# Relative bias shifted by predicated copies instead of through DRAM, with part of the early weight loads issued by ACT

**Profiler page.** One profiled execution on the slowest core, in us unless ns is written; L12 is line 12 of the kernel. 1 busy time (PEld: TensorE's weight loads), 2 busy tenths in 40 slices (PEclk: granted clock), 3 DMA queues, 4 the chain that ended last, 5 costly groups with the idle time before them and its releaser, 6 DMA issues.

```text
span 309.6 us, 3426 instructions; the slowest of 8 cores (304.1 to 309.6 us)
## 1 busy us (share of the span) xinstructions
PE 247.2 (80%) x1342; PEld 163.2 (53%) x1342; DVE 126.7 (41%) x154; ACT 112.8 (36%) x165; POOL 96.5 (31%) x41
## 2 busy tenths in 40 slices
PE   0899000889979999999989999998799987675674
PEld 0535000455438888888867774652466645443432
DVE  0500002127295999999959983031211110100001
ACT  1201000246668877787759701035311110120002
POOL 1000000001383999999959990000000000000000
PEclk9999755699999999999999999999999999999979
DMA  7999999910029999999999999999999999999991
GB/s 182 312 312 345 336 340 346 331 62 0 1 90 309 319 343 330 313 335 344 350 339 346 347 345 305 349 343 315 328 335 344 348 337 351 337 322 339 278 355 38
DMA packets 14315, 90.59 MB, mean 293 GB/s; under 512 B 1646, under 2 KB 2286, under 8 KB 4060
## 3 DMA queue, kind: packets, MB, share of 16 engines
q1 hardware_dynamic: 13440, 89.69, 86.5%
q10 hardware_dynamic: 860, 0.68, 0.9%
HBM read 90.01 MB, written 0.35 MB: 292 GB/s over the span
## 4 chain that ended last, share of the span: by engine, by line
PE 38%; DMA 34%; DVE 20%; ACT 3%; ACTq 2%; issue 1%
DVE w_lo L560 14%; DMA late<-in_w_gu 11%; DMA raw<-in_w_dn 10%; PE banks L818 9%; DMA work<-bias_scratch 9%; PE banks L783 5%; PE banks L791 5%; PE banks L774 3%; PE banks L762 3%; PE banks L840 2%; DMA bias_scratch<-work 2%; DMA tabs<-in_tabs 2%; PE banks L809 2%; PE banks L850 2%; ACT w_hi L382 2%; DVE work L689 1%
## 5 line engine op out<-in xcount | busy, mean ns | idle before, releaser
L553 POOL TENSOR_TENSOR w_lo<-raw,w_hi 128x640 fp32r<-128x640 f32 x33 | 95.1, 2918 | 89.0 <-ACT w_hi L382 89.0
L560 DVE TENSOR_TENSOR w_lo<-raw,w_hi 128x1408 fp32r<-128x1408 f32 x33 | 77.2, 2372 | 11.7 <-ACT w_hi L382 11.6
L382 ACT ACTIVATE w_hi<-raw 128x2048 fp32r<-128x2048 f32 x33 | 62.5, 1914 | 7.1 <-PE banks L791 5.0
L783 PE MATMUL banks<-late,x_own 128*64 128x256 f32 x208 | 24.2, 382 | 4.0 <-DMA late<-in_w_gu 3.2
L791 PE MATMUL banks<-w_hi,x_hi 128*128 128x512 f32 x88 | 24.6, 401 | 0.9 <-ACT x_hi L458 0.9
L791 PE MATMUL banks<-w_hi,x_lo 128*128 128x512 f32 x88 | 23.6, 390 | 0.0
L791 PE MATMUL banks<-w_lo,x_hi 128*128 128x512 f32 x88 | 23.6, 390 | 0.0
L783 PE MATMUL banks<-raw,x_own 128*64 128x256 f32 x176 | 20.8, 383 | 2.5 <-DMA raw<-in_w_gu 2.5
L762 PE MATMUL banks<-late,xg 128*128 128x512 f32 (+1 forms) x48 | 21.7, 604 | 0.3 <-DMA late<-in_w_in 0.3
L783 PEld LDWEIGHTS banks<-late,x_own 128*64 128x64 f32 x208 | 14.9, 137 | 11.4 <-issue 2.8
L875 PE MATMUL banks<-tabs,z 128*128 128x128 f32 x2 | 0.7, 434 | 24.8 <-DVE z L644 24.8
(11 more groups left out here) (174 smaller groups left out, 288.3 us busy)
## 6 DMA issues: line engine op xcount, KB each, us to landing
raw<-in_w_gu SPq DMA_DIRECT2D x31, 1024.0 KB, 32.3
late<-in_w_gu SPq DMA_DIRECT2D x13, 1024.0 KB, 31.4
raw<-in_w_dn SPq DMA_DIRECT2D x11, 1024.0 KB, 15.1
late<-in_w_dn SPq DMA_DIRECT2D x7, 1024.0 KB, 33.2
late<-in_w_in SPq DMA_DIRECT2D x5, 1024.0 KB, 16.0
raw<-in_w_o SPq DMA_DIRECT2D x5, 1024.0 KB, 12.9
raw<-in_w_in SPq DMA_DIRECT2D x5, 1024.0 KB, 11.8
late<-in_w_o SPq DMA_DIRECT2D x3, 1024.0 KB, 26.2
```

The lines of the kernel that those rows point to most:

```text
L382: a.activation(w_hi[:, place(n), :], piece(n), ACT.Copy).then_inc(hi_ready, 1)
L553: g_.tensor_tensor(w_lo[:, place(n), LO_DVE:], piece(n)[:, LO_DVE:], w_hi[:, place(n), LO_DVE:].bitcast(F32), ALU.subtract).then_inc(lo_po ...
L560: v.tensor_tensor(w_lo[:, place(n), 0:LO_DVE], piece(n)[:, 0:LO_DVE], w_hi[:, place(n), 0:LO_DVE].bitcast(F32), ALU.subtract).then_inc(lo_ ...
L783: mm = pe.matmul(into[h * CH:(h + 1) * CH, 0:HALF], x_own[:, k0 + k, 0:CH], piece(n)[:, k * BANK + h * HALF:k * BANK + (h + 1) * HALF], st ...
```

**Old kernel.**

| | before |
|---|---|
| time, median of 3 runs | 313.69 us (312.16 to 313.95) |
| the profiled execution: its own time | 311.55 us |
| its span on the slowest core | 309.6 us (304.1 to 309.6 over 8 cores) |
| PE, DVE, ACT, POOL busy | 247.2, 126.7, 112.8, 96.5 us |
| DMA moved | 90.59 MB, mean 293 GB/s |
| ACT's eight issues of the bias reads (L418) | from 20.16 to 25.28 us |
| SP's issues of the 12 DMAs up to piece 7; of piece 8 | from 0.75 to 8.67 us, and 3.57 us from 8.71 us on |

**Task.**

```python
def _band_bias(rel_bias):
    qi = jnp.arange(CHUNK)[:, None]                  # 64 queries
    kn = jnp.arange(WINDOW)[None, :]                 # 128 keys
    rel = kn - (WINDOW_CHUNKS - 1) * CHUNK - qi
    b = rel_bias[_t5_bucket(rel)]
    return jnp.transpose(b, (2, 0, 1)).reshape(N_KV_HEADS, GQA_GROUP, CHUNK, WINDOW)

def _window_sink_attention(q, k, v, sink, bias):
    ...
    sc = jnp.einsum('bcqkgd,bcnkd->bkgcqn', q, kb) * (HEAD_DIM ** -0.5)
    sc = sc + bias[None, :, :, None]
    ...

def reference(...):
    bias = _band_bias(rel_bias)
    for l in range(DEPTH):
        h = _rmsnorm(x, norm_mix[l])
        z = h @ w_in[l]
        a = _window_sink_attention(q, k, v, attn_sink[l], bias)
        m = _multiscale_pool(p, pool_w[l], pool_scale[l])
        x = x + jnp.concatenate([a, m], axis=-1) @ w_o[l]
        h = _rmsnorm(x, norm_ffn[l])
        x = x + (jax.nn.silu(h @ w_gate[l]) * (h @ w_up[l])) @ w_down[l]
    return _rmsnorm(x, norm_final)
```

**Patch.** The shift is done in place on SBUF. Row q must move by 63 - q, a number of six bits; for each bit (32, 16, 8, 4, 2, 1) DVE copies the values that lie so far to the right over the row, on those rows alone whose distance has the bit (a table of six columns, loaded with the others). The four instructions that spread the shifted rows into the bias of the two token groups move from DVE to POOL. The ACT queue loses the two stores and the eight reads, and issues pieces 3, 5, 7, 9, 11, 13 and 15; SP issues all others.

```diff
+SHIFTS = (32, 16, 8, 4, 2, 1)
+def moved_rows():
+    distance = CH - 1 - np.arange(P) % CH
+    return np.stack([distance // shift % 2 for shift in SHIFTS], axis=1).astype(np.int32).view(np.float32)
...
+        by_act = range(3, EARLY + RAW, 2)
         @block.sync
...
+                if n in by_act:
+                    continue
...
         @block.scalar
...
             a.activation(bias_rows..., banks[:, 4:6, :]..., ACT.Copy).then_inc(bias_rows_ready, 1)
-            a.wait_ge(bias_rows_ready, 1)
-            for h in range(2):
-                rows = bias_dram.ap().rearrange("(h q n) -> h q n", h=2, q=BIAS_ROWS)[h]
-                a.dma_start(rows, bias_rows[h * CH:h * CH + BIAS_ROWS, :, :].rearrange("p j r -> p (j r)")).then_inc(bias_stored, 16)
-            a.wait_ge(bias_stored, 32)
-            row = NT * REL
-            for h in range(2):
-                for j in range(NT):
-                    shifted = bass.AP(bias_dram, h * BIAS_ROWS * row + j * REL + CH - 1,
-                                      [[row - STEP, CH // STEP], [row - 1, STEP], [1, WIN]])
-                    a.dma_start(bias_by_key[h * CH:(h + 1) * CH, j, :], shifted).then_inc(bias_loaded, 16)
+            for n in by_act:
+                a.dma_start(piece(n), sources[n]).then_inc(loaded[buffer_of(n)], 16)
             a.wait_ge(squares_summed, 1)
             a.activation(rms[:, 0:1], b[6][:, 0:1], ACT.Sqrt, bias=eps[:, 0:1])
...
         @block.gpsimd
...
+            g_.wait_ge(bias_moved, len(SHIFTS))
+            for g in range(2):
+                g_.tensor_copy(bias[:, g, :, 0:CH], bias_rows[:, :, CH:WIN]).then_inc(bias_ready, 1)
+                g_.tensor_tensor(bias[:, g, :, CH:], bias_rows[:, :, 0:CH],
+                                 absent[:, g:g + 1].unsqueeze(2).to_broadcast([P, NT, CH]), ALU.add).then_inc(bias_ready, 1)
...
         @block.vector
...
             v.reciprocal(rstd[:, 0:1], rms[:, 0:1]).then_inc(rstd_ready, 1)
-            v.wait_ge(bias_loaded, 2 * NT * 16)
-            for g in range(2):
-                v.tensor_copy(bias[:, g, :, 0:CH], bias_by_key[:, :, CH:]).then_inc(bias_ready, 1)
-                v.tensor_scalar(bias[:, g, :, CH:], bias_by_key[:, :, 0:CH], absent[:, g:g + 1], None, ALU.add).then_inc(bias_ready, 1)
+            v.wait_ge(bias_rows_ready, 1)
+            width = REL
+            for i, shift in enumerate(SHIFTS):
+                width -= shift
+                if i:
+                    v.wait_ge(bias_moved, i)
+                v.copy_predicated(bias_rows[:, :, 0:width], shifted_rows[:, i:i + 1].unsqueeze(2).to_broadcast([P, NT, width]),
+                                  bias_rows[:, :, shift:shift + width]).then_inc(bias_moved, 1)
             v.wait_ge(piece_done, P2)
             v.wait_ge(rstd_ready, 1)
             v.tensor_scalar(z[:, 0, 0:BANK], b[0], rstd[:, 0:1], None, ALU.mult).then_inc(kvp_scaled, 1)
```

More of the change, by code:

```diff
@@ L34 @@
 BAND = 112
-STEP = 8
-BIAS_ROWS = CH // STEP + STEP - 1
+SHIFTS = (32, 16, 8, 4, 2, 1)
 BANK = 512
@@ L77 @@
 C_ONEHOT = C_REL + NQ
-C_IDENT = C_ONEHOT + REL + 1
+C_SHIFT = C_ONEHOT + REL + 1
+C_IDENT = C_SHIFT + len(SHIFTS)
 N_TABS = C_IDENT + P
@@ L139, in build @@
         bias_rows = work[:, 3 * BANK:3 * BANK + NT * REL].rearrange("p (j r) -> p j r", j=NT)
-        bias_by_key = work[:, 4 * BANK + HALF:5 * BANK + HALF].rearrange("p (j k) -> p j k", j=NT)
-        bias_dram = nc.dram_tensor("bias_scratch", (2 * BIAS_ROWS * NT * REL,), F32)
         score = work[:, 0:2 * BANK].rearrange("p (g j k) -> p g j k", g=2, j=NT)
@@ L166, in build @@
         onehot = tabs[0:NB, C_ONEHOT:C_ONEHOT + REL]
+        shifted_rows = tabs[:, C_SHIFT:C_SHIFT + len(SHIFTS)].bitcast(mybir.dt.uint32)
         ident = tabs[:, C_IDENT:C_IDENT + P]
@@ L225, in build @@
         bias_rows_ready = sem("bias_rows_ready")
-        bias_stored = sem("bias_stored")
-        bias_loaded = sem("bias_loaded")
+        bias_moved = sem("bias_moved")
         bias_ready = sem("bias_ready")
@@ L335, in halves @@
             return 2 * e + h + 1
+        sources = []
+        for l in range(L):
+            sources += [w_in[l, i] for i in range(N_KVP + N_P2 + N_Q)] + [w_o[l, i] for i in range(N_O)]
+            sources += [w_gu[l, i] for i in range(N_GU)] + [w_dn[l, i] for i in range(N_DN)]
+        by_act = range(3, EARLY + RAW, 2)
         block = ctx.enter_context(nc.Block())
@@ L340, in _ @@
         def _(sp):
[L341 to L344, removed]
             sp.dma_start(x_home[:, :], xT_in).then_inc(xT_loaded, 16)
@@ L550, in _ @@
             g_.memset(pool_rows[3 * P // 4:BAND, :], 0.0).then_inc(pool_cleared, 1)
+            g_.wait_ge(pool_cleared, 2)
+            g_.wait_ge(tabs_loaded, 16)
+            g_.wait_ge(bias_moved, len(SHIFTS))
[3 more added lines that the diff above has]
+                                 absent[:, g:g + 1].unsqueeze(2).to_broadcast([P, NT, CH]), ALU.add).then_inc(bias_ready, 1)
             for n in range(GU0, NP):
@@ L1112 @@
             "xT": transposed(np.concatenate([own, previous, older])),
-            "tabs": np.ascontiguousarray(np.concatenate([cols, absent_keys(core), on_all_rows(buckets), np.eye(P, dtype=np.float32)], axis=1)),
+            "tabs": np.ascontiguousarray(np.concatenate([cols, absent_keys(core), on_all_rows(buckets), moved_rows(), np.eye(P, dtype=np.float32)], axis=1)),
             "pool_own": np.ascontiguousarray(pools[0:CH]),
```

**Effect.** Faster: a run takes 8.3% less time than it did.

| | before | changed |
|---|---|---|
| time, median of 4 runs each | 312.93 us (312.06 to 313.95) | 287.52 us (286.29 to 289.87) |
| ratio of the times | | 0.9174, 95% interval 0.912 to 0.9227 |
| the profiled execution: its own time, its span | 311.55, 309.6 us | 286.29, 284.1 us |
| DMA moved, mean rate | 90.59 MB, 293 GB/s | 90.24 MB, 318 GB/s |
| mean granted TensorE clock of the cores | 0.947 to 0.957 | 0.988 to 0.999 |

A forecast was written before the change was run, and what follows sets the result against it. It took one wait, DVE's for the strided bias reads with PE behind it, as the bound: 24.8 + 1.7 = 26.5 us, limited to about 26 by the stream, less 1 for waits; 313.7 - 25 = 288.7, said 288.5 us, between 284.5 and 295.

The forecast's parts named there:

- PE would resume at 30.3 instead of 55.1 us, 24.8 us: At the scaling of k and v: without DVE's wait for the bias, PE goes straight on after piece 2, gaining 24.8 us.
- Piece 3 would take 3.65 instead of 5.38 us: PE's work on piece 3, right after the former stall: not having stood idle, PE does it 1.7 us faster.
- The six copies would take about 4.7 us and end at about 25: DVE's shift on SBUF: 4.7 us, done at about 25 us, with k and v scaled before PE has ended piece 2.
- POOL's four instructions would be in time: The bias instructions moved to POOL: needed only at the scores, some 12 us later.
- The stream would hardly pause, and the end would follow its restart: Weight stream, nearly empty from 70 to 92 us before: it hardly pauses; the end follows its restart, about 26 us gained.
- The premise: Weight stream after its restart: the queues are full from there to the end, so the end follows the moment of restart.
- 1 us was taken off for pieces that two queues deliver later: Early weight pieces: two queues sharing the engines deliver pieces 2 and 4 later, piece 4 near 34 us; waits cost 1 us.
- The way to the other side: ACT's seven issues block 3.57 us each, PE resumes near 44, end about 313 us; chances 0.03 within 1%, 0.01 slower.
- The two terms of the gain: At the stall and piece 3: 24.8 us of PE standstill plus 1.7 us from faster piece 3, 26.5 us at the restart.
- 0.5 us for the stream: At the restart: the stream, which hardly pauses, limits the gain from 26.5 us to about 26.

**Why the prediction was right, and where it missed.**

The main cause of the 25.4 us (312.93 to 287.52 us) is that DVE no longer stands, ahead of the scaling of the first k and v, for a bias that went through DRAM; behind k and v stood PE, which was idle from 30.3 to 55.1 us. With the DRAM trip kept and only the four instructions that take its result given to POOL, the kernel took 299.32 us, beside 315.19 us before and 292.45 us changed, all on one chip. So 15.9 of 22.7 us there come from where the wait stood in DVE's order, and 6.9 us from the trip itself, which is still late for the scores.

- *PE would resume at 30.3 instead of 55.1 us, 24.8 us.* The transposes behind k and v came at 31.6 us, 23.5 us earlier. The missing 1.3 us is the difference of the two cores that the profiles show, not of the kernels. On these two PE reached piece 2 at 26.0 instead of 24.7 us, since its first eight matmuls began 0.2 us later (11.86 instead of 11.68) and took 6.33 instead of 5.21 us. Over all eight cores piece 2 began at 23.4 to 26.5 us before and 23.8 to 26.0 after, 25.2 and 25.1 in the mean, and the transposes moved from 54.5 to 30.6 us in the mean, by 23.9 us. PE waited nowhere between piece 0 and the queries.
- *Piece 3 would take 3.65 instead of 5.38 us, as PE would not have idled.* It took 3.60 us. The granted clock, 0.50 (1.2 GHz) from 55 to 59 us before, after PE had stood since 30.3 us, was 1.00 (2.4 GHz) in that work after.
- *The six copies would take about 4.7 us and end at about 25.* They took 4.90 us and ended at 26.1 us, just as piece 1's results were there to be scaled; k and v were scaled by 27.7 us, 3.9 us before PE came to them. With the copies left out, so that the bias stayed unshifted, the kernel took 293.1 us, beside 292.45 us with them on the same chip: they cost nothing.
- *POOL's four instructions would be in time.* They ended at 28.2 us, the scores at 43.7 us.
- *The stream would hardly pause, and the end would follow its restart.* In the profile of the changed kernel the stream ran at 199 GB/s from 62 to 70 us instead of at 15 from 70 to 92. The work behind piece 8 moved by 25.6 us and the end of the span by 25.5. The premise has a limit that the prediction did not name: on a second chip, where the granted clock was 0.81 from 90 to 120 us, the change brought 22.7 us (315.19 to 292.45). There the copy behind piece 8 came at 66.9 instead of 63.6 us and the stream ran at only 31 GB/s from 62 to 70 us; later, a pair of pieces in the split feed-forward is paced by PE (6.56 us) instead of DVE (5.83 us), and slices of the DMA row fall to 235 and 295 GB/s. Together these make the changed kernel slower there. Why the kernel before lost less on that chip, and the change so brought 2.7 us less, is not shown: no profile of the kernel before was taken on it.
- *1 us was taken off for pieces that two queues deliver later.* That was the small miss: in the profile of the changed kernel PE waits for no piece in its first 60 us. With all pieces back on SP the kernel took 292.17 us, against 292.45 us with the split. The Trainium skill (DMA: Bandwidth & Descriptors, Issuing engines are not separate DMA queues) says that initiating DMAs on several engines saves only the sequencer's issue time; these two times agree. The issues themselves were also no gain here: with all pieces on SP, too, PE waited for none in the first 70 us of its profile.
- *The way to the other side was that ACT's issues block.* In the changed kernel the seven took 3.9 us. The mechanism is real, though: with the DRAM reads ahead of them in ACT's queue, four of them took 13.17 us and held ACT's roots until 41.4 us.

The two terms of the gain, PE's standstill and the faster piece 3, made 26.5 us; less the 1.3 us by which PE came later to the place of the stall they are 25.2, and 25.6 were measured at piece 8. The prediction came to 25 by another way: it took off 0.5 us for the stream and 1 us for waits that never came. No trace shows the 1 us. The 0.5 us stays open: on the slowest cores the end moved as far as the restart within 0.1 us, but in the mean of the eight cores the copy behind piece 8 moved by 25.9 us (88.4 to 62.5) and the span by 24.9 (306.9 to 282.1). What made up for the two is that the slowest core of the changed profile was 1.3 us late from the start. The mechanism was right; that the gain was met within half a microsecond is in part luck. Of the 1.0 us between the 288.5 predicted and the 287.5 measured, 0.8 is that the kernel before itself came out at 312.93 instead of 313.69 us with a fourth run.

Of the 28 us that the strided reads took before (eight DMAs of 32 KB in runs of 512 bytes, which makes 512 runs and not the 1,024 named ahead of the prediction), part was their company in the queues. With the DRAM trip kept, and seven of the weight pieces taken out of SP's queue and put behind the reads, the reads ended at 45.3 us, where they ended at 52.4 us in the kernel before and at 52.9 us on the same chip with all pieces on SP; the kernel took 306.86 instead of 314.13 us. The Trainium skill (DMA: Bandwidth & Descriptors, Queues, rings and completion order) says that each DMA engine takes turns between the queues that have work for it, a packet at a time. That the same reads ended 7 us earlier when less stood in the other queue agrees with that; the order of the packets itself was not looked at. The whole of the 28 us was not taken apart: no run did the reads with the weights held back.

**What to carry to other kernels.**

An engine that runs one fixed order of instructions turns a wait for something needed late into a wait for everything behind it: look first at what stands behind the longest wait, and whether another engine can take it, before making the thing waited for faster. Here that alone gave 15.9 of 22.7 us. Where an early stall drains a weight stream whose later pieces wait for the compute, the end moves by as much as the restart does, as long as the stream or an engine whose speed has not changed paces the rest. And a few microseconds of extra work on an engine that would otherwise stand idle can be free, as the six copies of 4.9 us were here.

**What the runs showed of the hardware.**

The granted TensorE clock differed from chip to chip for the same kernel: 0.988 to 0.999 over the cores in one profile of the changed kernel, 0.876 to 0.947 on another chip. From 90 to 120 us, where PE worked without a pause on both chips, it was 1.00 on all cores of the first, and on the second 0.81 on six cores and 0.90 on cores 0 and 1. On the slowest core the split matmuls took 432 ns instead of 389 ns (medians of L803, 128 x 512), and the kernel 292.45 instead of 287.52 us. The 0.81 is between the two levels of 1.2 and 2.4 GHz that the other stretches show. The Trainium skill (TensorE: Matmul & The Clock Gate, Seeing it yourself) describes such a state, a peak-current limiter that takes a die to 13/16 of 2.4 GHz, 1.95 GHz; 13/16 is 0.8125, which the level on the second chip agrees with, while the first one never shows it in that stretch. The trace differs in one point: it was not the whole die at once, as core 0 was granted 1.00 from 95 to 100 us of its span, where core 3 of the same die had 0.81. The kernel before differed less between the chips (315.19 against 312.93 us), so the ratio measured on the first, 0.917, was 0.929 on the other.

Six predicated copies over 3,300 f32 a row, with a mask broadcast along the row, took 4.90 us on DVE, 1.5 ns an element. ACT's queue took seven 1 MB issues in 3.9 us when it was empty and stood 13.17 us on four of them behind eight small reads and three other pieces, so how long an issue held its engine depended here on what else stood in the queues.
